# Hybrid attention block on eight cores: c broadcast over 97 rows, warm-up products in lots, column sums in four sets, another order on VectorE

**Profiler page.** One profiled execution on the slowest core, in us unless ns is written; L12 is line 12 of the kernel. 1 busy time (PEld: TensorE's weight loads), 2 busy tenths in 40 slices (PEclk: granted clock), 3 DMA queues, 4 the chain that ended last, 5 costly groups with the idle time before them and its releaser, 6 DMA issues.

```text
span 178.2 us, 2395 instructions; the slowest of 8 cores (169.9 to 178.2 us)
## 1 busy us (share of the span) xinstructions
PE 166.8 (94%) x896; PEld 125.9 (71%) x896; DVE 111.3 (62%) x213; ACT 73.6 (41%) x119; POOL 27.6 (15%) x35
## 2 busy tenths in 40 slices
PE   7978999999999999986998999999999999999970
PEld 4668987888888886654664886667888866579640
DVE  0446489999999870108952799669999332162042
ACT  2574175444455519129347546405111161544020
POOL 6600010010000350000007205004910000000001
PEclk9996599999999999998799999999999999999996
DMA  3899999999998434942199544489763049993001
GB/s 103 204 349 222 347 327 339 329 345 337 336 338 291 152 118 122 349 150 88 11 280 416 237 123 165 183 214 372 263 215 111 6 130 300 390 405 74 4 0 59
DMA packets 10252, 39.24 MB, mean 220 GB/s; under 512 B 1153, under 2 KB 1153, under 8 KB 9346
## 3 DMA queue, kind: packets, MB, share of 16 engines
q1 hardware_dynamic: 10242, 39.10, 66.4%
HBM read 38.83 MB, written 0.26 MB: 219 GB/s over the span
## 4 chain that ended last, share of the span: by engine, by line
PE 43%; issue 26%; DMA 15%; POOL 5%; ACT 4%; DVE 4%; SPq 1%; POOLq 0%; DVEq 0%; ACTq 0%
PE bank L953 18%; PE bank L1010 11%; DMA raw<-w_units 10%; POOL w_lo L401 5%; DMA x_all<-x_in 5%; PE bank L986 4%; PE bank L961 3%; PE bank L902 2%; ACT w_hi L421 2%; PE bank L916 2%; DVE mod_in L635 1%; DVE sq L666 1%; ACT h_hi L451 1%; PE bank L926 1%; DVE w_lo L651 1%
## 5 line engine op out<-in xcount | busy, mean ns | idle before, releaser
L1010 PE MATMUL bank<-w_lo,h_hi 128*128 128x512 f32 x64 | 26.7, 417 | 2.7 <-DVE w_lo L651 2.3
L1010 PE MATMUL bank<-w_hi,h_hi 128*128 128x512 f32 x64 | 25.7, 402 | 0.0
L1010 PE MATMUL bank<-w_hi,h_lo 128*128 128x512 f32 x64 | 25.6, 400 | 0.0
L401 POOL TENSOR_TENSOR w_lo<-raw,w_hi 128x1024 fp32r<-128x1024 f32 x7 | 17.6, 2519 | 51.1 <-ACT w_hi L421 51.1
L421 ACT ACTIVATE w_hi<-raw 128x1024 fp32r<-128x1024 f32 x16 | 16.8, 1052 | 14.1 <-DMA raw<-w_units 14.0
L635 DVE CUSTOM_DVE_ANT_0 mod_in<-mod_in,c_act,x_all 128x1024 f32<-128x1024 f32 x16 | 19.9, 1276 | 0.0
L986 PE MATMUL bank<-raw,h_own 128*64 128x256 f32 x160 | 19.3, 386 | 0.0
L1010 PEld LDWEIGHTS bank<-w_lo,h_hi 128*128 128x128 f32 x64 | 12.3, 192 | 8.9 <-DVE w_lo L651 3.1
L651 DVE TENSOR_TENSOR w_lo<-raw,w_hi 128x1024 fp32r<-128x1024 f32 x10 | 12.2, 1221 | 8.5 <-ACT w_hi L421 7.6
L986 PEld LDWEIGHTS bank<-raw,h_own 128*64 128x64 f32 x160 | 10.7, 138 | 7.2 <-issue 2.4
L902 PE MATMUL bank<-ones 128*128 128x128 f32 x66 | 13.7, 383 | 2.2 <-ACT sq L429 1.2
(11 more groups left out here) (139 smaller groups left out, 249.2 us busy)
## 6 DMA issues: line engine op xcount, KB each, us to landing
raw<-w_units SPq DMA_DIRECT2D x40, 512.0 KB, 7.3
mod_in<-mod_t SPq DMA_DIRECT2D x7, 1024.0 KB, 15.8
raw<-gate_t SPq DMA_DIRECT2D x8, 512.0 KB, 5.6
raw_late<-w_units SPq DMA_DIRECT2D x4, 512.0 KB, 9.6
x_all<-x_in SPq DMA_DIRECT2D x2, 512.0 KB, 8.9
mod_in<-mod_t SPq DMA_DIRECT2D x2, 512.0 KB, 11.5
x_all<-x_in SPq DMA_DIRECT2D x1, 544.0 KB, 5.5
x_all<-x_in SPq DMA_DIRECT2D x2, 256.0 KB, 9.6
```

The costliest lines, as they stand in the source:

```text
L401: g.tensor_tensor(lo_of(w), raw_of("w", w), hi_of(w).bitcast(F32), ALU.subtract).then_inc(s_wlp, 1)
L1010: ins = t_.matmul(bank[j][:, :], h[:, kk, j * P:(j + 1) * P], src[:, k * SEQ:(k + 1) * SEQ], start=(kk == 0 and n == 0), stop=(kk == KC - ...
```

**Old kernel.**

- median of 3 runs: 178.68 us
- the profiled execution, its own time: 180.01 us
- its span on the slowest core (7): 178.2 us
- spans of cores 0 to 7: 176.4, 170.1, 169.9, 174.4, 170.1, 176.3, 170.3, 178.2 us
- granted clock of cores 0 to 7, mean: 0.966, 0.993, 0.988, 0.970, 0.992, 0.962, 0.990, 0.963
- core 7, TensorE, VectorE, ScalarE busy: 166.8, 111.3, 73.6 us

**Computes.**

```python
def _rmsnorm(x, gain):
    y = x32 * lax.rsqrt(jnp.mean(x32 * x32, axis=-1, keepdims=True) + EPS)
    return y.astype(x.dtype) * gain
...
    c_act = jax.nn.silu(c)                        # c: (1, 1024)
    mod = c_act @ w_mod[layer] + b_mod[layer]
    shift, scale, gate = jnp.split(mod, 3, axis=-1)
    h = _rmsnorm(x, norm_gain[layer]) * (1.0 + scale[:, None, :]) + shift[:, None, :]
    proj = h @ w_in[layer]                        # x: (1, 512, 1024)
...
    y = jnp.concatenate([y_a, y_b], axis=-1) @ w_out[layer]
    x = x + gate[:, None, :] * y
    return _rmsnorm(x, final_gain)
```

**Modification.** The row of c is put in partition 96 of a tile whose rows 0 to 95 VectorE sets to zero, and both broadcast products take 97 rows of ones and of that tile. The products of `keep_warm` are dealt out anew, with waits on squares, on scaled chunks and on modulation sums between the lots. VectorE adds four pairs instead of six, and the column sums take four sets of four products instead of two. On VectorE, `mod_sum(0, 1)` goes from before the statistics to behind them, and `mod_sum(0, 0)` and the gain from before the first scaling of x to behind it.

```diff
--- before.py
+++ after.py
@@ -27,6 +27,7 @@
 PAIRS = (N_FOX + N_DSA) // 2
 HALF = D_MODEL // 2
 FOLD, FROW = 64, 96
+C_ROW = 96
 BIG = 1.0e30
 LOW = -3.0e38
 TAKEN = -3.4e38
@@ -146,7 +147,7 @@
         sel_f, _, _ = sb("sel_f", [P, QT, 2, HEAD], at=a_q)
         q_t, _, _ = sb("q_t", [P, 3, 4, OWN])
         probs, a_b, _ = sb("probs", [P, 2, SEQ])
-        c_row, _, _ = sb("c_row", [1, D_MODEL], at=a_b)
+        c_row, _, _ = sb("c_row", [P, D_MODEL], at=a_b)
         pt, _, _ = sb("pt", [P, 2, SEQ])
         g_t, _, _ = sb("g_t", [P, PAIRS, OWN])
         y_f, _, _ = sb("y_f", [P, PAIRS, OWN])
@@ -194,6 +195,7 @@
         s_sel = sem("bias_selector_ready")
         s_slope = sem("slope_rows_ready")
 
+        s_czero = sem("c_rows_zeroed")
         s_cb = sem("c_broadcast")
         s_th = sem("c_tanh")
         s_cact = sem("c_act_steps")
@@ -322,7 +324,7 @@
 
         @block.sync
         def _(sp):
-            sp.dma_start(c_row[:, :], c_in).then_inc(s_c, 16)
+            sp.dma_start(c_row[C_ROW:C_ROW + 1, :], c_in).then_inc(s_c, 16)
             for i, chunks in enumerate(X_PIECES):
                 c = slice(0 if i == 0 else N_SMALL + chunks.start * SEQ, N_SMALL + chunks.stop * SEQ)
                 sp.dma_start(x_all[:, c], x_in[P * c.start:P * c.stop].rearrange("(p w) -> p w", p=P)).then_inc(s_x[i], 16)
@@ -657,14 +659,14 @@
                 v.tensor_tensor(h_lo[:, k, :], h_f[:, k % 2, :], h_hi[:, k, :].bitcast(F32), ALU.subtract)\
                     .then_inc(s_hlo, 1)
 
+            v.memset(c_row[0:C_ROW, :], 0.0).then_inc(s_czero, 1)
             silu(0)
             silu(1)
-            for n, (into, other) in enumerate(((0, 1), (2, 3), (0, 2), (4, 5), (0, 4), (6, 7))):
-                dve.wait_ge(s_sq, (2, 4, 4, 6, 6, 8)[n])
-                if n in (2, 4):
-                    dve.wait_ge(s_acc, n)
+            for n, (into, other) in enumerate(((0, 1), (2, 3), (0, 2), (4, 5))):
+                dve.wait_ge(s_sq, (2, 4, 4, 6)[n])
+                if n == 2:
+                    dve.wait_ge(s_acc, 2)
                 v.tensor_tensor(sq[:, into, :], sq[:, into, :], sq[:, other, :], ALU.add).then_inc(s_acc, 1)
-            mod_sum(0, 1)
             dve.wait_ge(s_ss, 1)
             v.tensor_scalar(var[:, :], bank[0][:, 0:QT], 1.0 / D_MODEL, EPS, ALU.mult, ALU.add).then_inc(s_var, 1)
             dve.wait_ge(s_var, 1)
@@ -679,11 +681,12 @@
             dve.wait_ge(s_newton, 2)
             v.scalar_tensor_tensor(out=rstd[:, :], in0=newton[:, :], scalar=1.5, in1=root[:, :],
                                    op0=ALU.add, op1=ALU.mult).then_inc(s_rstd, 1)
+            mod_sum(0, 1)
+            dve.wait_ge(s_r, 1)
+            v.tensor_tensor(xt[:, 0, :], xt[:, 0, :], bank[R_BANK][:, :], ALU.mult).then_inc(s_xv, 1)
             mod_sum(0, 0)
             mod_gain(0)
-            dve.wait_ge(s_r, 1)
-            for k in range(2):
-                v.tensor_tensor(xt[:, k, :], xt[:, k, :], bank[R_BANK][:, :], ALU.mult).then_inc(s_xv, 1)
+            v.tensor_tensor(xt[:, 1, :], xt[:, 1, :], bank[R_BANK][:, :], ALU.mult).then_inc(s_xv, 1)
             split_lo(0)
             h_low(0)
             dve.wait_ge(s_rs, 1)
@@ -903,22 +906,24 @@
 
             pe.wait_ge(s_cst, 1)
             keep_warm(3)
+            pe.wait_ge(s_czero, 1)
             pe.wait_ge(s_c, 16)
             for n in range(2):
-                t_.matmul(bank[C_BANK + n][:, :], ones[0:1, :], c_row[0:1, n * SEQ:(n + 1) * SEQ],
+                t_.matmul(bank[C_BANK + n][:, :], ones[0:C_ROW + 1, :], c_row[0:C_ROW + 1, n * SEQ:(n + 1) * SEQ],
                           start=True, stop=True).then_inc(s_cb, 1)
-            keep_warm(11)
-            pe.wait_ge(s_sq, 6)
+            keep_warm(18)
+            pe.wait_ge(s_sq, 2)
             keep_warm(4)
-            for k in (0, 6):
-                pe.wait_ge(s_acc, 5 + k // 6)
+            pe.wait_ge(s_sq, 4)
+            keep_warm(3)
+
+            for k in (0, 4, 6, 7):
+                pe.wait_ge(*{0: (s_acc, 3), 4: (s_acc, 4), 6: (s_sq, 7), 7: (s_sq, 8)}[k])
                 for j in range(QT):
                     ins = t_.matmul(bank[0][:, j:j + 1], sq[:, k, j * P:(j + 1) * P], ones[:, 0:1],
-                                    start=(k == 0 and j == 0), stop=(k == 6), skip_group_check=True)
-                if k == 0:
-                    keep_warm(1)
+                                    start=(k == 0 and j == 0), stop=(k == 7), skip_group_check=True)
             ins.then_inc(s_ss, 1)
-            keep_warm(7)
+            keep_warm(5)
             pe.wait_ge(s_ident, 2)
 
             pe.wait_ge(s_rstd, 1)
@@ -926,7 +931,11 @@
                 ins = t_.matmul(bank[R_BANK][:, j * P:(j + 1) * P], rstd[:, j:j + 1].broadcast_to([P, P]),
                                 ident[:, :], start=True, stop=True)
             ins.then_inc(s_r, 1)
-            keep_warm(7)
+            keep_warm(4)
+            pe.wait_ge(s_xv, 1)
+            keep_warm(4)
+            pe.wait_ge(s_mm, 2)
+            keep_warm(3)
             pe.wait_ge(s_hhi, 1)
 
             tiles = [0, 1, 2, 3, 4, 5, 6, 7]
```

**Predicted.** A chain to the first projection product, then nearly gapless TensorE, on the slowest core. With a clock fall: sums -0.5 to +0.7, fewer products -1.0, modulation sum +1.3; forecast 177.8 us (about 175 without falls), range 174.0 to 180.8.

**Outcome.** The edit cost 1.1% of the run time.

| | before | after |
|---|---|---|
| median of 19 runs each | 178.69 us | 180.89 us |
| ratio to before, 95% interval | | 1.0112 [1.0076, 1.0148] |
| the profiled execution, its own time | 180.01 us | 179.71 us |
| its span on the slowest core (7) | 178.2 us | 177.9 us |
| spans of cores 0 to 7 | 176.4, 170.1, 169.9, 174.4, 170.1, 176.3, 170.3, 178.2 us | 176.5, 177.0, 175.5, 175.6, 176.9, 176.6, 176.9, 177.9 us |

The change makes the kernel 1.1% slower. The ratio compares only executions in which the chip was in its faster state, so it is not the quotient of the two medians. The profiled execution of before was one of its longer ones and that of after its shortest, so the two slowest cores compare badly. The mean core went from 173.2 to 176.6 us.

What follows compares the result with a forecast made beforehand.

Steps and rivals of the forecast that it cites:

- the start of the first projection product counts in full: Head: a chain binds until that product, 18.97 us on core 2, 23.90 on core 7; behind it TensorE works nearly gapless.
- only the slowest core counts, and that it would gain: Whole kernel: the slowest core sets the time; its gain is small with a clock fall, giving 177.8 us.
- the four sets take 3.8 us at full clock: Column sums on TensorE: four sets take 3.8 us at full clock, 6.8 at half, where two sets stood.
- the 24 to 27 us given for such a core: First projection product on a slow core that still loses its clock in the sums: at 24 to 27 us.
- The named way to a slower time: Column sums: four sets alone lower every core's clock, 12 of 16 sums at half clock on the latest; about 180.8 us.
- a core that keeps its clock: Head of a slow core without a clock fall: first projection product at about 22 us, 2 to 3 us earlier.
- the sums: Column sums in the head, on a slow core that loses its clock: -0.5 to +0.7 us.
- the fewer products: Ahead of the rstd broadcast: five warm-up products instead of seven save about 1.0 us at half clock, nothing at full.
- the case that it held for the likelier: Head: the clock falls on at least one core, so the slowest core gains little; 177.8 us.
- a modulation sum adds 1.3 us to the chain: VectorE: one modulation sum, 1.28 us, moves behind rstd; only one of two hides behind the broadcast of rstd; +1.3.
- the broadcast of c over 97 rows would help by an early clock or do nothing: Start of the head: it may end up to 1.5 of its 3.78 us earlier if it brings the clock up early.
- More products in that wait: Head, ahead of the squares: x lands later than the c broadcast ends, and more warm-up products fill that wait.

**Why the prediction was wrong.**

The forecast was 177.8 us with a range up to 180.8, and the change took 180.89 against 178.69 us before. A pair is below cores 0/1, 2/3, 4/5 or 6/7.

**That the start of the first projection product counts in full, as TensorE works nearly without a gap behind it: this step failed.** It holds for the 54.6 us behind that product, the same before and after on every core. Then TensorE waits for a unit of weights, and this wait, counted from the start of the index scores ahead of it (1.13 us of products), is no constant. On the mean of the eight cores of the profiled executions it went from 2.61 to 4.12 us, and the twelve products behind it from 3.15 to 4.49 us, as they ran at half clock on 7 cores in place of 1. These 2.8 us are most of the 3.4 us that the mean core lost (173.2 to 176.6 us); the head lost only 0.5 us. The prediction put this term at nothing. It is the main cause of the slower kernel: the head lets the two cores of a pair out in step, both then wait longer for the same weights, and the clock falls behind the wait. The account is that of the mean core; how the loss of the slowest core divides was not measured by itself.

**Why the wait grew.** In every pair of the kernel before, one core had its last square by 11.6 to 12.7 us and the other at 13.4 to 14.3, and on the later core the clock had fallen, which widened the distance to 4.2 to 7.0 us. With the change the early core lost its lead (first product at 21.3 to 21.9 us in place of 18.5 to 19.3), since it paid for four sets of sums (3.63 us in place of 2.17 on core 1) and for the modulation sum (1.3 us); the late one gained in three of four pairs, and these three stood 1.1 us apart or less. With 60 warm-up products in place of 11 in the unchanged kernel, which lengthens the head and puts all cores in step, the wait rose from 2.61 to 3.76 us. With only the two sets of sums put back in the changed kernel, the pairs stood 2.0 to 5.4 us apart and the wait fell to 2.99 us. Over eight profiled executions of the two kernels and six variants, pairs under 1.5 us apart wait 4.13 us, pairs 3 us apart and more 2.58. The Trainium skill, in "HBM Reference", section "Specifications (TRN2)", says that the two cores of a pair share the bandwidth of one memory domain. The traces go that way: on core 1 the stretch ahead of the wait moved 265 GB/s at a DMA share of 0.95 after the change, and 321 GB/s at 0.87 before, and on the mean core 278 GB/s at 0.90 and 293 at 0.75. That the shared memory is what holds the transfers up is inferred from this and from the pairs; three cores moved more than before, and no run shows it by itself.

**That only the slowest core counts, and that it would gain: half right.** The latest first product came at 24.07 us in place of 25.57, and core 7's 1.84 us earlier. But the early cores are not without a part in it: once both cores of a pair came out together, the wait grew on both. Over 21 more executions of the kernel before, and 16 of the changed one, the slowest core had a median span of 176.0 and 178.8 us, and the median over all their cores was 173.4 and 176.8 us.

**That the four sets take 3.8 us at full clock, and that on at least one core the clock falls: right.** They took 3.6 to 3.7 us on seven cores, and the clock fell in the head on 6 of 8. But on all but one core it fell behind the sums or at their very end, so that the slow sums of up to 6.8 us did not come (4.8 us at most in the changed kernel), and only one first product lay in the 24 to 27 us given for such a core, at 24.07. The named way to a slower time, 180.8 us by 12 of 16 sums at half clock, did not happen: that it is so near to the measured 180.89 is luck. The first product of core 7 at 22.06 us, which the prediction had for a core that keeps its clock, is luck as well, as its clock fell behind the sums. With the two sets alone put back the kernel took 1.0046 [1.0001, 1.0091] of the time before.

**The sum of these terms.** For a core that loses its clock the prediction added -0.5 to +0.7 us for the sums, -1.0 for the fewer products and +1.3 for the modulation sum. That is -0.2 to +1.0 us, or 23.7 to 24.9 us on core 7 and not up to 27, and no gain to speak of; the 177.8 us does not follow from the case that it held for the likelier. The -1.0 us for two fewer warm-up products ahead of the broadcast of rstd was near: where the clock had fallen by then, it was 2.1 us from the last sum to the broadcast in place of 3.0, and at full clock 1.4 in place of 1.5.

**That a modulation sum adds 1.3 us to the chain: right.** From the end of the broadcast of rstd to the first product it was 1.74 us before and 3.07 after, on every core. Putting VectorE's old order back in the changed kernel did not give all of it back, since warm-up products then stood in the way: that stretch went to 2.76 us on the mean core, and the path behind the first product got 0.44 us shorter; the kernel took 1.0084 [1.0025, 1.0142]. With both order and sets put back it took 0.9959 [0.9904, 1.0013]: as far as these intervals tell, the two parts together are all of the loss, and what is left of the change is not clear of no effect.

**That the broadcast of c over 97 rows would help by an early clock or do nothing: not seen through.** The broadcast took 3.2 to 3.8 us in place of 3.78, at most 0.6 us less where up to 1.5 had been allowed. Alone it made the kernel slower, 1.0189 [1.0080, 1.0298] from few runs. There the eleven warm-up products ahead of the squares took 3.13 us on core 1 (5.06 on core 7 before) and left TensorE idle for 2.35 us, and for up to 5.1 us on another core; the clock fell in the head on 7 of 8 cores, in place of 4. That this idle time is the cause of the slower kernel is likely and not shown. More products in that wait were rightly named: with the broadcast and the lots together the kernel took 0.9959.

What stays open: how much of the 1.0112 is the wait and how much the clock behind it. Ten warm-up products in the wait kept the clock at 2.4 GHz on all cores, brought the twelve products from 4.49 to 2.95 us on the mean core, and gave 1.0061 [1.0008, 1.0114], which is half a per cent by the middles and not clear by the intervals. Whether the step of two neighbours is enough, or that of all cores counts too, rests on the correlation by pairs alone (-0.86, against -0.37 to -0.47 with the cores paired otherwise). And a distance made on purpose between the cores of a pair was not tried.

**What to carry to other kernels.**

In a kernel that loads the same weights on all cores, look at the cores by pairs before you even out their starts: here pairs 3 us apart and more waited 1.5 us less than pairs under 1.5 us apart, and the clock behind the wait was low on 2 of 20 cores in place of 14 of 22. Follow a delay or a gain in the head to every later place where TensorE waits for a transfer, and compare that wait on all cores, not only on the slowest. Count warm-up products in time and not in number: when the clock rose earlier here, eleven products covered 3.13 us, where they had covered 5.06.

**What the runs showed of the hardware.**

- The granted clock can read 1.00 while products run at the low rate: in the first 6 us before, the two products of 128x512 from one row took 3.78 us and the warm-up products up to 11 us 0.46 us each, against 0.23 to 0.26 later. The products' own durations tell the rate there.
- In the changed kernel, with 97 rows in the broadcast of c, every core ran 20 or 21 records of warm-up products in the 2 us from 8 to 10 us; in the kernel before, with one row, it was 11 to 14. The early rise is not certain: with the same products up to there, three cores of the kernel with order and sets put back and one of that with ten products in the wait ran 13 to 15.
- In the changed kernel with the two sets of sums put back, with VectorE's order put back as well or not, the clock fell in the head on 11 of 16 cores, and these are the 11 on which TensorE had idled 0.7 us or more ahead of the sums; the other five had idled at most 0.34 us. With four sets back to back, 3.6 us of sums without another product between, it fell on 6 of 8 cores though none had idled more than 0.6 us there.
- The clock can fall behind a single wait in a stretch that is otherwise full of products: counted with the 1.13 us of products at its start, it did on 1 of 8 cores behind waits of 2.61 us in the mean, on 7 of 8 behind 4.12 us, and on none where ten warm-up products stood in a wait of 4.14 us. The Trainium skill, in "TensorE: Matmul & The Clock Gate", section "HAM oscillation — how this bites in real kernels", tells of the same course, a wait for a transfer between groups of products and the next group at half clock; here it cost 1.3 to 2.5 us on twelve products (2.95 us at 2.4 GHz, 4.3 to 5.4 us behind the fall).
- In each of the seven profiled executions with the usual head, one core of each pair had its last square 0.5 to 3.8 us ahead of the other, and which one changed from execution to execution.
